# Which engine issues the output stage's transfers in an eight-core attention and MLP block

### What is the reference?

```python
h = rms_norm(x, ln_pre_mix)
z = h @ w_in + b_in
c_q, c_kv, k_r, fq, fk, fv, f_logit, ga, gb = split(z)
# mixer A: latent attention, low-rank q and kv, rotary part shared by the heads
o_mla = causal_attention(q_mla, k_mla, v_mla, 96 ** -0.5);  y_mla = o_mla @ w_o_mla
# mixer B: forgetting attention, logits biased by cumulated log forget gates
o_fox = causal_attention(fq, fk, fv, 64 ** -0.5, cumsum(log_sigmoid(f_logit)));  y_fox = o_fox @ w_o_fox
# merge, output projection, MLP, sandwich norms
merged = sigmoid(ga) * y_mla + sigmoid(gb) * y_fox
x = x + rms_norm(merged @ w_out, ln_post_mix)
h2 = rms_norm(x, ln_pre_mlp)
x = x + rms_norm(square(relu(h2 @ w_ff1)) @ w_ff2, ln_post_mlp)
```

### Which lines change?

GpSimd issues eight kinds of the output stage's transfers that SyncE issued: the loads of the attention output (ot_ld), the own hidden rows (ho_ld), gates (sg_ld), x rows (xo_ld) and h2 (h2_ld), and the stores of x1, H2 and the FF1 result (x1_st, H2_st, a_st). ACT issues the gate stores (sg_st). SyncE keeps the rest. In the plan only weight loads (names in w or f) keep the pacing of GpSimd's transfers against the y stream, and the last four FF1 loads go from one place ahead of the second chunk's attention-output steps to four places behind them. The waits of each moved transfer are the same as before, now on the new engine.

```diff
     def on(self, eng, lag, *task):
...
-        if eng == "pool" and is_dma(name) and self.last:
+        if eng == "pool" and name[0] in "wf" and is_dma(name) and self.last:
             self.pace[task] = self.last
...
     def load_ot(j, m):
-        P.on("sp", 0, "ot_ld", j, m)
+        P.on("pool", 0, "ot_ld", j, m)
...
         if j:
-            P.on("sp", 1000, "sg_st", j, oc)
+            P.on("act", 1000, "sg_st", j, oc)
             if oc == 7:
-                P.on("sp", 0, "ho_ld", j - 1)
+                P.on("pool", 0, "ho_ld", j - 1)
...
-            P.on("sp", 1000, "sg_ld", j, oc + 2)
+            P.on("pool", 1000, "sg_ld", j, oc + 2)
...
-        P.on("sp", 0, "xo_ld", j, t)
+        P.on("pool", 0, "xo_ld", j, t)
...
-        P.on("sp", 6900, "x1_st", j, t)
+        P.on("pool", 6900, "x1_st", j, t)
...
-        P.on("sp", 1500, "H2_st", j, t)
+        P.on("pool", 1500, "H2_st", j, t)
...
-            out = [(0.0, lambda oc=oc: P.on("sp", 0, "sg_ld", j, oc)) for oc in range(2)]
+            out = [(0.0, lambda oc=oc: P.on("pool", 0, "sg_ld", j, oc)) for oc in range(2)]
...
-            P.on("sp", 1200, "a_st", j, oc // 2)
+            P.on("pool", 1200, "a_st", j, oc // 2)
...
-    ps = [(0.0, lambda: P.on("sp", 0, "ho_ld", 3))]
+    ps = [(0.0, lambda: P.on("pool", 0, "ho_ld", 3))]
...
-    ps += first[:16] + [(0.0, pool_now("ff1_ld", 4 + i)) for i in range(4)] + ot_steps(1) + first[16:]
-    ps.append((0.0, lambda: P.on("sp", 0, "h2_ld", 0)))
+    tail = ot_steps(1) + first[16:]
+    for i in range(4):
+        tail.insert(6 + 3 * i, (0.0, pool_now("ff1_ld", 4 + i)))
+    ps += first[:16] + tail
+    ps.append((0.0, lambda: P.on("pool", 0, "h2_ld", 0)))
...
-        ps.append((0.0, lambda j=j: P.on("sp", 0, "h2_ld", j)))
+        ps.append((0.0, lambda j=j: P.on("pool", 0, "h2_ld", j)))
...
-    P.on("sp", 0, "h2_ld", 3)
+    P.on("pool", 0, "h2_ld", 3)
...
+                elif name == "sg_st":
+                    j, oc = ix
+                    for mixer in range(2):
+                        act.wait_ge(*done("gate_ev", j, oc, mixer))
+                    e.dma_start(out=SG[j, oc], in_=tg[:, oc % NTG].rearrange("p m x -> p (m x)")).then_inc(*signal(*task))
...
+                elif name == "ho_ld":
+                    j, = ix
+                    for sem, value in final(*Y_TASKS):
+                        pool.wait_ge(sem, value)
+                    if j != 3:
+                        pool.wait_ge(*done("gate", j + 1, 7, 1))
+                    pool.wait_ge(*done("ho_st", j))
+                    e.dma_start(out=h2T[:].rearrange("p c t -> p (c t)"), in_=HOS[j]).then_inc(*signal(*task))
```

More of the change, by code:

```diff
@@ L1951, in gpsimd @@
                     e.tensor_tensor(out=yo[:, t % 2, :], in0=yo[:, t % 2, :], in1=x1l[:, t % 2, :], op=ALU.add).then_inc(*signal(*task))
+                elif name == "ho_ld":
[6 more added lines that the diff above has]
+                    e.dma_start(out=h2T[:].rearrange("p c t -> p (c t)"), in_=HOS[j]).then_inc(*signal(*task))
+                elif name == "ot_ld":
+                    j, m = ix
+                    for sem, value in final(*Y_TASKS):
+                        pool.wait_ge(sem, value)
+                    pool.wait_ge(*done("o_st", 4 * j + 2 * m))
+                    pool.wait_ge(*done("o_st", 4 * j + 2 * m + 1))
+                    if m:
+                        pool.wait_ge(*done("oT", j, 1))
+                    elif j:
+                        pool.wait_ge(*done("oT", j - 1, 3))
+                    e.dma_start(out=otu[:].rearrange("p s f -> p (s f)"), in_=OD[j, m]).then_inc(*signal(*task))
+                elif name == "sg_ld":
+                    j, oc = ix
+                    pool.wait_ge(*done("sg_st", j, oc))
+                    tg_freed(pool, tg_no(j, oc, load=True))
+                    e.dma_start(out=tg[:, oc % NTG].rearrange("p m x -> p (m x)"), in_=SG[j, oc]).then_inc(*signal(*task))
+                elif name == "xo_ld":
+                    j, t = ix
+                    for sem, value in final(*Y_TASKS):
+                        pool.wait_ge(sem, value)
+                    if 4 * j + t:
+                        pool.wait_ge(*done("W_add", *prev4(j, t, 1)))
+                    r0 = j * 512 + t * 128
+                    e.dma_start(out=xo_t[:], in_=xo[r0:r0 + 128, :]).then_inc(*signal(*task))
+                elif name == "x1_st":
+                    j, t = ix
+                    r0 = j * 512 + t * 128
+                    pool.wait_ge(*done("W_add", j, t))
+                    e.dma_start(out=X1[r0:r0 + 128, :], in_=x1t[:, t % 2, :]).then_inc(*signal(*task))
+                elif name == "H2_st":
+                    j, t = ix
+                    pool.wait_ge(*done("h2T_ev", j, t))
+                    e.dma_start(out=H2T[j].rearrange("p (c t) -> p c t", c=8)[:, :, t * 128:(t + 1) * 128], in_=h2st[:]).then_inc(*signal(*task))
+                elif name == "h2_ld":
+                    j, = ix
+                    pool.wait_ge(*done("H2_st", j, 3))
+                    pool.wait_ge(*done("gate", 0, 7, 1))
+                    if j:
+                        pool.wait_ge(*done("FF1", j - 1, 31))
+                    e.dma_start(out=h2T[:], in_=H2T[j].rearrange("p (c t) -> p c t", c=8)).then_inc(*signal(*task))
+                elif name == "a_st":
+                    j, u = ix
+                    for oc in (2 * u, 2 * u + 1):
+                        pool.wait_ge(*done("sq", j, oc))
+                    e.dma_start(out=A[j].rearrange("p (t k c) -> p t k c", t=4, k=32)[:, :, 2 * u:2 * u + 2, :], in_=ast[:, u % 2]).then_inc(*signal(*task))
@@ L2024, in sync @@
                     e.dma_start(out=QTm[:, :, c0:c0 + 128].rearrange("h r c -> r h c"), in_=qmst).then_inc(*signal(*task))
[L2025 to L2029, removed]
                 elif name == "ho_st":
@@ L2034, in sync @@
                     e.dma_start(out=HOS[k], in_=hTo[:].rearrange("p c t -> p (c t)")).then_inc(*signal(*task))
[L2035 to L2042, removed]
                 elif name == "q_ld":
@@ L2094, in sync @@
                     e.dma_start(out=gbcB[:, 1, :], in_=bcast_rows(g_pre_mlp_h, 0, D)).then_inc(*signal(*task))
[L2095 to L2139, removed]
```

### What did one profiled run look like?

How to read it: one execution, slowest core, us unless ns; L and a number is a source line. 1 busy time by engine, 2 the same in 40 slices (tenths; PEclk the granted TensorE clock), 3 DMA queues, 4 the chain that set the end, 5 groups by cost and what they waited for, 6 DMA issues and landing times.

```text
span 2125.8 us, 50969 instructions; the slowest of 8 cores (2102.3 to 2125.8 us)
## 1 busy us (share of the span) xinstructions
PE 1931.6 (91%) x18534; PEld 1126.0 (53%) x18534; DVE 787.3 (37%) x1612; ACT 1293.1 (61%) x1830; POOL 394.9 (19%) x448
## 2 busy tenths in 40 slices
PE   4877997799999999977999997899999999899998
PEld 2444664366666666644555554555555554344443
DVE  5665655555455553400000111334432557201111
ACT  4434663388788888866999886956767752111131
POOL 8212210211101111010000000133223323111221
PEclk9899998899999999996999998999999999899999
DMA  6786766466955867585454438463464444544201
GB/s 148 203 211 170 204 176 168 108 177 184 203 154 142 193 160 185 144 196 148 148 164 138 135 82 180 138 189 112 131 165 123 124 150 150 197 144 154 80 1 60
DMA packets 173291, 320.99 MB, mean 151 GB/s; under 512 B 46236, under 2 KB 110647, under 8 KB 168824
## 3 DMA queue, kind: packets, MB, share of 16 engines
q1 hardware_dynamic: 163042, 287.26, 47.1%
q0 software_dynamic: 8800, 29.84, 8.9%
q10 hardware_dynamic: 1206, 0.63, 0.2%
HBM read 256.60 MB, written 99.29 MB: 167 GB/s over the span
## 4 chain that ended last, share of the span: by engine, by line
PE 74%; DMA 8%; ACT 7%; DVE 5%; issue 4%; SPq 1%; POOL 0%; ACTq 0%; DVEq 0%; POOLq 0%
PE yb L1106 23%; PE sp L1244 18%; PE oa L1267 10%; PE sp L1316 5%; ACT PT L1523 5%; PE sp L1106 4%; PE oa L1316 3%; PE yb L1316 2%; PE yb L1290 2%; DMA KTf<-kfst_k 2%; PE oa L1106 1%; DMA KT<-KFX 1%; DMA otu<-OD 1%; DMA VV<-Vf 1%; PE yb L1133 1%
## 5 line engine op out<-in xcount | busy, mean ns | idle before, releaser
L1523 ACT ACTIVATE PT<-sp 128x1024 bf16<-128x1024 f32 x960 | 942.0, 1022 | 270.5 <-PE sp L1244 251.3
L1244 PE MATMUL sp<-QQ,KT 96*128 96x512 bf16 (+12 forms) x3328 | 647.8, 304 | 54.0 <-ACT PT L1523 27.4
L1267 PEld LDWEIGHTS oa<-VV,PT 128*128 128x128 bf16 x7680 | 361.3, 98 | 195.0 <-issue 20.0
L1267 PE MATMUL oa<-VV,PT 128*128 128x65 bf16 x7680 | 397.3, 195 | 11.2 <-DVE rd L1726 7.0
L1244 PEld LDWEIGHTS sp<-QQ,KT 96*128 96x128 bf16 (+1 forms) x3328 | 239.0, 99 | 189.0 <-issue 90.2
L1106 PE MATMUL yb<-h2T,wG 128*128 128x512 bf16 x800 | 207.5, 384 | 5.1 <-DMA h2T<-HOS 4.4
L1726 DVE RECIPROCAL rd<-oa 128x4 f32<-128x4 f32 x64 | 11.5, 180 | 329.8 <-PE oa L1267 329.7
L1904 POOL COPY hTo<-hT 128x256 bf16<-128x256 bf16 x64 | 58.1, 928 | 384.0 <-DVE hT L1389 352.0
L1106 PE MATMUL yb<-wfv,hT 128*128 128x512 bf16 x424 | 111.4, 399 | 8.2 <-DVE qmst L1389 4.6
L1939 POOL TENSOR_TENSOR mgT<-mtmp 128x512 bf16<-128x512 f32 x32 | 40.5, 1266 | 407.2 <-DVE mtmp L1747 407.2
L1523 ACT ACTIVATE PD<-sp 128x512 bf16<-128x512 f32 (+3 forms) x256 | 93.4, 444 | 33.9 <-PE sp L1249 31.6
(11 more groups left out here) (348 smaller groups left out, 2519.9 us busy)
## 6 DMA issues: line engine op xcount, KB each, us to landing
xt<-xb SPq DMA_DIRECT2D x64, 512.0 KB, 6.3
VV<-Vm SPq DMA_DIRECT2D x40, 520.0 KB, 5.3
VV<-Vf SPq DMA_DIRECT2D x40, 520.0 KB, 4.4
KT<-KTm SPq DMA_DIRECT2D x80, 256.0 KB
KT<-KTf SPq DMA_DIRECT2D x80, 256.0 KB
SG<-tg SPq DMA_DIRECT2D x24, 512.0 KB, 3.4
tg<-SG SPq DMA_DIRECT2D x24, 512.0 KB, 4.2
KT<-KR SPq DMA_DIRECT2D x80, 128.0 KB
```

What stands on the lines that cost most here:

```text
L1244: i = e.matmul(SP[sp][:, off:off + N], lhsT=KT[0:dk, n % NKV, (kb % 16) * 128:(kb % 16 + 1) * 128], rhs=QQ[0:dk, u % NQ, c0:c0 + N], start ...
L1267: i = e.matmul(OA[a][:, s * 65:(s + 1) * 65], lhsT=p128, rhs=VV[:, n // 2 % NVV, vo:vo + 65], start=new, stop=(last and blocks == 1))
L1523: i = e.activation(out=dst, in_=src, func=AF.Exp, scale=float(96 ** -0.5) if pr < 4 else 0.125)
```

### What were the times without the change?

| | |
|---|---|
| time, median of 3 runs | 2131.54 us (2129.82 to 2300.38) |
| time of the profiled execution | 2127.22 us |
| span of its slowest core, core 2 (all cores) | 2125.8 us (2102.3 to 2125.8) |
| TensorE matmul busy | 1931.6 us (91%) |
| ScalarE (ACT) busy | 1293.1 us (61%) |
| VectorE (DVE) busy | 787.3 us (37%) |
| GpSimd (POOL) busy | 394.9 us (19%) |
| SyncE's hardware queue | 287.26 MB, 47.1% of the DMA engines' span |
| GpSimd's software queue | 29.84 MB, 8.9% |

### Faster or slower?

Faster: a run takes 1.3% less time than it did.

The changed kernel takes 2102.64 us (2130.68 before in the same comparison): a ratio of 0.9873, 95% interval 0.9843 to 0.9903. One of four executions, of either kernel, ran in a slower state with a lower clock on one die (2256.26 and 2300.38 us); ratios and intervals here compare the others. Of the profiled execution (2104.1 us) the slowest core is core 1, with 2102.6 us; the others take 2076.8 to 2094.1 us.

The account below looks back on a forecast made before the run. TensorE was taken as the output stage's limit, losing time at its opening and where GpSimd bursts weight loads. 2131.5 - 24 + 5 is about 2112, with freed keys 2107 us, range 2080 to 2134.

Parts of the forecast that it names:

- 24 us of gain in two holes: Output stage, 910 to 1010 and 1285 to 1325 us: half of 30 us and 9 of 11 us come back.
- 5 more for freed key loads: Key loads no longer queued behind large stores and loads: a little more gain, taking the forecast from about 2112 to 2107 us.
- The largest term: Opening of the output stage, 910 to 1010 us: half of the 30 us lost by TensorE comes back.
- the second hole: 1285 to 1325 us: 323 matmuls where 439 would fit, about 11 us lost, of which 9 were expected back.
- a cost that hardly came: 5 us charged in all for GpSimd issue, ACT's gate stores and W2 loads waiting at the end.
- Weight loads ordered behind the own-hidden loads can no longer all go at the opening: GpSimd's in-order queue at the output stage's opening: own-hidden loads wait for gates, so of twelve weight loads perhaps four remain.
- Half of the 30 us that TensorE loses at the opening: 910 to 1010 us: 331 matmuls missing at the neighbour's rate, about 30 us; half expected back.
- 9 of 11 us: 1285 to 1325 us: spreading the last four FF1 loads behind both attention-output loads frees 9 of about 11 us.
- Keys freed of their queue should give a little more: Key and value loads no longer queue behind 512 KB gate stores and 1 MB loads: from about 2112 to 2107 us.
- Costs of 5 us: 118 GpSimd transfers at 0.55 us (65 us), 24 ACT stores (some 8 us), W2 loads behind the last store: 5 us charged.
- The hole at the start of FF2: At the end, 21.34 of 30 us busy: W2 loads wait for the last store, now GpSimd's; within the 5 us charged.
- The strongest way to the other side: GpSimd transfers wait behind adds and squares; TensorE stalls a few us in each of twelve W steps: 2140 us; slower by over 2% 0.05.

### Why was the prediction right, and where its terms were off?

The main cause, outright: more than half of the gain comes from breaking up a burst of twelve weight loads that GpSimd sent out in 6.4 us when the output stage opened. Waits that hold those loads back, in the kernel before with nothing moved, give a ratio of 0.9927 (0.9911 to 0.9943); the whole change gives 0.9873 (0.9843 to 0.9903). With the burst a value tile of 520 KB took 20.6 us to land in the opening, with the waits alone 5.3 us. The rest, about half a per cent, comes from the moved transfers. The whole change with the burst restored gives 0.9975 (0.9955 to 0.9995), but of what it loses against the changed kernel only half lies in the first 250 us of the output stage: 10 us there, and 10 us near 1400 us, where the granted clock falls to 0.50 on six of eight cores and the cause is open.

- **2107 us were forecast (2080 to 2134), 2102.64 us measured.** The forecast was a sum of 24 us of gain in two holes less 5 us of cost, and 5 more for freed key loads. The largest term held in mechanism and size; that the sum came so near is partly luck, since a term that was too large (the second hole) and a cost that hardly came stand against one that was too small (the moved transfers).
- **"Weight loads ordered behind the own-hidden loads can no longer all go at the opening": right, and it is the mechanism.** They go out at 918, 986, 1059 and 1139 us, from the second group on behind own-hidden loads that wait 66 to 77 us for gates. The pacing in the plan did not do that before: it set their order only, and nothing on the chip made them wait.
- **Half of the 30 us that TensorE loses at the opening (910 to 1010 us) was to come back: right in sum.** By matmuls 23 us come back there (1022 matmuls for 767) and 8 us are lost again by 1100 us, net 15; the waits alone lower the mean time of the eight cores by 13.1 us. The third group, with three FF1 loads of 1 MB, slows a gate store to 15 us, and gates have two buffers. A burst that is split is paid in smaller pieces, not for nothing.
- **9 of 11 us were to come back where the last four FF1 loads are spread (1285 to 1325 us): seen in the trace, not in the time by itself.** The stretch has 421 matmuls for 323 in the changed kernel. Done alone the new places gave 0.9988 (0.9959 to 1.0018), 2.5 us in the mean of the eight cores with a standard error of 1.7, and added to the timed loads they took 0.9927 to 0.9924. This is the term of the sum that was taken too simply: a hole closed in one stretch was counted as time gained at the end. Where the rest went is open.
- **"Keys freed of their queue should give a little more": too small.** Timed loads and new FF1 places without any moved transfer gave 0.9924 (0.9898 to 0.9951), the whole change 0.9873, so the moves themselves are worth about half a per cent, some 11 us, though the intervals overlap. In the mean of the eight cores the timed loads and new places gave 14.9 us, 21.1 with the own-hidden loads and gate stores moved, 24.2 with only the others moved, each with its own waits gone; which is worth more stays open. So does the reason. The forecast named the shared queue; but before, SyncE's in-order list also stood some 110 us from 1285 to 1600 us at waits of moved transfers for other engines' results, and after at none, and no run separates the two. With the burst on, moving the transfers shortened the landing of a value tile in the opening only from 20.6 to 17.5 us; with the burst held back it did not shorten it (5.3 us unmoved, 6.5 moved). The Trainium skill, "DMA: Bandwidth & Descriptors", section "Queues, rings and completion order", says that each DMA engine takes packets in turn from the queues that have work. The first pair of landing times agrees in direction; no run shows the turn-taking itself.
- **Costs of 5 us were charged and hardly seen.** GpSimd's busy time rose from 394.9 to 469.6 us, 75 us for 118 transfers (65 forecast). The 24 stores cost ACT 0.33 us each, 8 us, where TensorE does not wait for it. The hole at the start of FF2 stayed 99 us behind the last attention matmul, and the waits in it grew from 8.7 to 10.4 us.
- **The strongest way to the other side, GpSimd's in-order list stalling TensorE in the W steps, did not come.** That would have taken the gain and more. GpSimd's adds did wait for x rows (13.3 us over four of sixteen), but from 1270 to 1450 us TensorE's longest wait for a transfer was 2.8 us.

### To carry to other kernels

Look at what an engine issues without a wait when a stage opens: loads that are needed hundreds of microseconds later may take the DMA engines from the tiles that are needed now, and an order in a plan holds nothing back unless something waits. A transfer that waits, put in an in-order list, holds back all behind it; here that throttle was the larger part of the gain, and a few explicit waits gave more than half of the whole with no transfer moved. Test a change of queues by keeping the times of the transfers fixed, or the two effects are taken for one.

### What was not expected of the hardware?

Issuing plain transfers from GpSimd was no loss. Each took 0.53 to 0.89 us of GpSimd where SyncE takes 0.32 us or more, and gate loads landed in 4.7 us (median) instead of 4.2, though in 4.2 as well in two other runs that had them on GpSimd. The Trainium skill, "DMA: Bandwidth & Descriptors", section "Issuing engine by pattern", gives simple loads to Sync and calls its path generally faster; the issue times here agree, the landing times show no clear difference, and for the kernel taking the transfers off SyncE counted more.

The same 320.99 MB went in fewer packets, first line before, second after:

```profile
DMA packets 173291, 320.99 MB, mean 151 GB/s; under 512 B 46236, under 2 KB 110647, under 8 KB 168824
```

```profile
DMA packets 143595, 320.99 MB, mean 153 GB/s; under 512 B 29852, under 2 KB 77879, under 8 KB 139128
```

With only the own-hidden loads and gate stores moved the count was 173291 again, with only the other seven kinds moved 143595: so some of these seven are cut into larger packets when GpSimd issues them. Which, and whether it matters for the time, no run here shows.
